# Norm sums of a forgetting attention from high and low squares, one slot later, and a reordered tail of the hybrid layers

**Profile.** How to read it: one execution, slowest core, us unless ns; L and a number is a source line. 1 busy time by engine, 2 the same in 40 slices (tenths; PEclk the granted TensorE clock), 3 DMA queues, 4 the chain that set the end, 5 groups by cost and what they waited for, 6 DMA issues and landing times.

```text
span 2770.7 us, 41751 instructions
## 1 busy us (share of the span) xinstructions
PE 2666.2 (96%) x17218; PEld 2109.2 (76%) x17218; DVE 1625.6 (59%) x2919; ACT 1158.9 (42%) x2016; POOL 9.4 (0%) x21
## 2 busy tenths in 40 slices
PE   7999999999999999999998899999999988999998
PEld 6777888877666788886886667888878766788886
DVE  6887646664555865667556755443465577533334
ACT  3654324234555432424546543221355466322222
POOL 0000000000000000000000000000000000000000
PEclk9999999999999999999999999999999999999999
DMA  8364555532221465553330024444433200223222
GB/s 307 117 219 135 190 178 184 177 128 84 70 76 61 130 204 192 188 197 109 107 129 3 3 69 130 136 149 147 142 129 107 84 3 8 94 99 99 94 97 84
DMA packets 92092, 336.40 MB, mean 121 GB/s; under 512 B 10480, under 2 KB 10736, under 8 KB 91776
## 3 DMA queue, kind: packets, MB, share of 16 engines
q1 hardware_dynamic: 86656, 314.87, 34.6%
q10 hardware_dynamic: 3936, 14.64, 1.5%
q0 software_dynamic: 1312, 4.23, 0.5%
HBM read 331.57 MB, written 2.13 MB: 120 GB/s over the span
## 4 chain that ended last, share of the span: by engine, by line
PE 83%; DVE 8%; ACT 6%; issue 2%; DMA 1%; DVEq 0%; ACTq 0%
PE bank L669 22%; PE bank L671 21%; PE bank L670 21%; PE bank L688 1%; PE bank L947 1%; PE bank L689 1%; PE bank L690 1%; PE bank L918 1%; PE bank L932 1%; ACT probs L2325 1%; PE bank L730 1%; PE bank L731 1%; PE bank L732 1%; DVE weights_low L1283 1%; DMA weight_ring<-stream 1%
## 5 line engine op out<-in xcount | busy, mean ns | idle before, releaser
L1283 DVE TENSOR_TENSOR weights_low<-weight_ring,weights_high 128x1024 fp32r<-128x1024 f32 x404 | 493.8, 1223 | 423.0 <-ACT weights_high L2056 422.5
L669 PE MATMUL bank<-in_high,weights_high 128*128 128x512 f32 x1800 | 706.6, 393 | 5.2 <-DVE in_low L1434 2.8
L671 PE MATMUL bank<-in_high,weights_low 128*128 128x512 f32 x1800 | 700.8, 389 | 0.0
L670 PE MATMUL bank<-in_low,weights_high 128*128 128x512 f32 x1800 | 700.8, 389 | 0.0
L2056 ACT ACTIVATE weights_high<-weight_ring 128x1024 fp32r<-128x1024 f32 x404 | 424.7, 1052 | 409.4 <-PE bank L671 309.7
L669 PEld LDWEIGHTS bank<-in_high,weights_high 128*128 128x128 f32 x1800 | 338.0, 188 | 80.9 <-DVE in_low L1434 5.1
L671 PEld LDWEIGHTS bank<-in_high,weights_low 128*128 128x128 f32 x1800 | 338.0, 188 | 70.8
L670 PEld LDWEIGHTS bank<-in_low,weights_high 128*128 128x128 f32 x1800 | 338.1, 188 | 69.8 <-issue 0.7
L669 PE MATMUL bank<-hidden_split,weights_high 128*128 128x512 f32 x896 | 349.5, 390 | 0.0
L671 PE MATMUL bank<-hidden_split,weights_low 128*128 128x512 f32 x896 | 348.6, 389 | 0.0
L670 PE MATMUL bank<-hidden_split,weights_high 128*128 128x512 f32 x896 | 348.6, 389 | 0.0
(11 more groups left out here) (395 smaller groups left out, 3342.3 us busy)
## 6 DMA issues: line engine op xcount, KB each, us to landing
weight_ring<-stream SPq DMA_DIRECT2D x596, 512.0 KB, 3.4
mixer_out<-cmp ACTq DMA_DIRECT2D x6, 1024.0 KB, 4.9
hidden<-forget_rows POOLq DMA_DIRECT2D x16, 256.0 KB, 3.6
residual<-x ACTq DMA_DIRECT2D x4, 512.0 KB, 8.2
mixer_out<-cmp SPq DMA_DIRECT2D x2, 1024.0 KB, 6.3
out<-mixer_out ACTq DMA_DIRECT2D x4, 512.0 KB, 2.7
constants<-consts ACTq DMA_DIRECT2D x1, 1821.5 KB, 10.5
silu_c<-c ACTq DMA_DIRECT2D x2, 512.0 KB, 4.5
```

Source lines behind the costliest of these rows:

```text
L669: pe.matmul(bank[:, :], WHI[:, z, cols], high, start=(k == 0), stop=False)
L670: pe.matmul(bank[:, :], WHI[:, z, cols], low, start=False, stop=False)
L671: ins = pe.matmul(bank[:, :], WLO[:, z, cols], high, start=False, stop=(k == ktiles - 1))
L1283: v.tensor_tensor(WLO[:, z, :], ring[:, n % RING, :], WHI[:, z, :].bitcast(F32), ALU.subtract).then_inc(*mark("weights_low", "low", n))
```

**Old kernel.**

- median of 3 runs: 2773.98 us (2769.49 to 2777.08)
- profiled execution: 2772.18 us, span 2770.7 us
- TensorE matmul busy: 2666.2 us (96% of the span)
- VectorE busy: 1625.6 us (59%)
- ScalarE busy: 1158.9 us (42%)
- mean granted TensorE clock: 0.997
- from 640 to 850 us (forgetting attention): TensorE busy: 202.45 of 210.00 us

**Computes.**

```python
def rms_norm(x, g):
    xf = x.astype(jnp.float32)
    y = xf * lax.rsqrt(jnp.mean(xf * xf, axis=-1, keepdims=True) + RMS_EPS)
    return (y * g.astype(jnp.float32)).astype(x.dtype)

def fox_attention(u, w_in, b_f, q_norm_g, k_norm_g, w_out):
    proj = u @ w_in
    q, k, v, g, fl = jnp.split(proj, [D_MODEL, 2 * D_MODEL, 3 * D_MODEL, 4 * D_MODEL], axis=-1)
    q = rms_norm(q.reshape(bn, sn, FOX_HEADS, FOX_HD), q_norm_g).transpose(0, 2, 1, 3) * (FOX_HD ** -0.5)
    k = rms_norm(k.reshape(bn, sn, FOX_HEADS, FOX_HD), k_norm_g).transpose(0, 2, 1, 3)
    ...
    for blk in range(sn // FOX_BLOCK):
        ...
        s = jnp.einsum('bhtd,bhsd->bhts', q[:, :, t0:t1], k[:, :, :t1]).astype(jnp.float32)
        s = s + f_cum[:, :, t0:t1, None] - f_cum[:, :, None, :t1]
        p = jax.nn.softmax(jnp.where(mask, s, -jnp.inf), axis=-1)
        outs.append(jnp.einsum('bhts,bhsd->bhtd', p.astype(v.dtype), v[:, :, :t1]))
    ...
    return (o * jax.nn.sigmoid(g)) @ w_out

def gated_delta_net(qkv, a, b, z, conv_w, A_log, dt_bias, norm_w):
    ...
    o = rms_norm_2(o, norm_w) * jax.nn.silu(z.reshape(B, S, H, dk).astype(f32))

def hybrid_layer(...):
    ...
    x = x + gt_m * (jnp.concatenate([o_a, o_b, o_c], axis=-1) @ w_out)
```

**Modification.** The square of a query or key tile is written twice, once in float32 and once rounded to fp32r (`fox_high`). VectorE writes their difference (`fox_low`). Two fp32r products with an fp32r copy of the constant matrix take the place of the float32 one. The query norm moves from slot `r` = 1, behind the product, to the start of the fill of slot 2; the key norm from slot 2 to the start of the fill of slot 3; the roots and the scalings move with them. In the hybrid layers, the norm sums of heads 0 and 1 move from the first fill of slot 32 to its last, that of head 2 joins head 3 in slot 33, and the second panel of the output projection is prepared in slot 32 instead of behind the attention.

```diff
@@ -471,6 +471,9 @@
     gla_banks = lambda hp: (B[4], B[5], B[2], B[3]) if hp == 0 else (B[6], B[7], B[4], B[5])
     NF = H[0:FOX_H, 31, :]
     QG = COL[:, 80:81]
+    fox_squares = lambda z: H[:, 8 + 2 * z, :]
+    fox_high, fox_low = (lambda z: HSPLIT[:, 1, 9 + z, :]), (lambda z: HSPLIT[:, 1, 11 + z, :])
+    FOX_MEAN = HSPLIT[:, 1, 13, 0:P]
     fox_tile = lambda hp, z: H[:, 4 * (hp % 2) + z, :]
 
     fox_bias = lambda hd: H[:, 20 + hd % 4, :]
@@ -594,7 +597,7 @@
     STEPS = {(1 + n // 2, n % 2): what for n, what in enumerate(delta_steps())}
     assert len(STEPS) == 2 * (HYB_SLOTS - 3)
 
-    NORM_HEADS = {(HYB_SLOTS - 2, 0): (0, 1), (HYB_SLOTS - 2, 1): (2,), (HYB_SLOTS - 1, 0): (3,)}
+    NORM_HEADS = {(HYB_SLOTS - 2, 1): (0, 1), (HYB_SLOTS - 1, 0): (2, 3)}
     norm_bank = lambda h: B[(0, 1, 6, 7)[h]]
     LATE = (0, 1, 2, 4, 5, 6, 7, 3)
     cols_half = lambda g: slice(256 * g, 256 * g + 256)
@@ -953,8 +956,10 @@
 
             def norm(hp, z):
                 bank = gemm_bank(("fnorm", hp, z))
-                pe.wait_ge(*at("fox_square", hp, z))
-                ins = pe.matmul(bank[:, :], const("mean64"), H[:, 8 + 2 * z, :], start=True, stop=True)
+                pe.wait_ge(*at("fox_mean_split"))
+                pe.wait_ge(*at("fox_square_low", hp, z))
+                pe.matmul(bank[:, :], FOX_MEAN, fox_high(z), start=True, stop=False)
+                ins = pe.matmul(bank[:, :], FOX_MEAN, fox_low(z), start=False, stop=True)
                 ins.then_inc(*mark("tensor_fox", "fox_mean", hp, z))
 
             def first_norms(i):
@@ -973,6 +978,8 @@
             def fill(d, part):
 
                 hp, r = d // 4 + 1, d % 4
+                if part == 0 and r > 1 and hp < KT:
+                    norm(hp, r - 2)
                 if part == 0 and hp < KT:
                     for name, of, a, b in FOX_FILL[r]:
                         gemm_some((name, hp + of), a, b)
@@ -984,9 +991,6 @@
                     ins = gemm_some(("fg", KT - 1), 2 * r, 2 * r + 2)
                     if r < 3:
                         ins.then_inc(*mark("tensor_fox", "fox_input_free", r))
-                if part == 1 and r in (1, 2) and hp < KT:
-                    norm(hp, r - 1)
-
             def out_free(d):
                 if d % 4 == 0:
                     if d == 0:
@@ -1699,6 +1703,13 @@
             prepare(ahead(("fv", 0, 3)))
             prepare(ahead(("fq", 0)))
             prepare(ahead(("fk", 0)))
+
+            def square_low(hp, z):
+                v.wait_ge(*at("fox_square", hp, z))
+                v.tensor_tensor(fox_low(z), fox_squares(z), fox_high(z).bitcast(F32), ALU.subtract).then_inc(
+                    *mark(sem, "fox_square_low", hp, z))
+            square_low(0, 0)
+            square_low(0, 1)
             prepare(ahead(("fv", 1, 1)))
             normed(0, 0)
             normed(0, 1)
@@ -1716,8 +1727,10 @@
                 if hp < KT:
                     if part == 0 and r != 2:
                         prepare(ahead((("fq", hp), ("fk", hp), None, ("fg", hp - 1))[r]))
+                    if part == 0 and r > 1:
+                        normed(hp, r - 2)
                     if part == 1 and r in (1, 2):
-                        normed(hp, r - 1)
+                        square_low(hp, r - 1)
                 elif part == 0 and r == 0:
                     prepare(ahead(("fg", KT - 1)))
                 elif hp == KT and part == 1 and r < 3:
@@ -1824,7 +1837,6 @@
                 v.wait_ge(*at("causal"))
             attention_and_delta(l)
             input_low(3, M[:, 3, :], ("hyb_high", l, 3), ("hyb_low", l, 3))
-            prepare(split_panels[hyb_turn(l) + 1] + 1)
             gate = hyb_mod(l, 2)
             for m in range(KT):
                 gated(("hyb_out", l, m), m, gate, ("x_new", "hyb", l, m))
@@ -1860,6 +1872,7 @@
                     delta_step(l, *STEPS[d, part])
                 if (d, part) == (HYB_SLOTS - 2, 0):
                     gated_half(l, 1)
+                    prepare(split_panels[hyb_turn(l) + 1] + 1)
                 if d == HYB_SLOTS - 1:
                     for h in (2 * part, 2 * part + 1):
                         v.wait_ge(*at("gdn_rms", l, h))
@@ -2357,7 +2370,8 @@
                 key, tile = ("fk" if z else "fq", hp), fox_tile(hp, z)
                 evict(key, tile)
                 s.wait_ge(*at("evicted", key))
-                s.activation(H[:, 8 + 2 * z, :], tile, ACT.Square).then_inc(*mark(sem, "fox_square", hp, z))
+                s.activation(fox_squares(z), tile, ACT.Square).then_inc(*step(sem))
+                s.activation(fox_high(z), tile, ACT.Square).then_inc(*mark(sem, "fox_square", hp, z))
 
             def root(hp, z):
                 s.wait_ge(*at("fox_mean", hp, z))
@@ -2376,6 +2390,7 @@
                 s.activation(gt, gt, ACT.Ln, bias=1.0).then_inc(*step(sem))
                 s.wait_ge(*last(sem))
                 s.activation(gt, gt, ACT.Exp, scale=-1.0).then_inc(*mark(sem, "fox_gate", hp))
+            s.activation(FOX_MEAN, const("mean64"), ACT.Copy).then_inc(*mark(sem, "fox_mean_split"))
             raw(0, 0)
             raw(0, 1)
             prepare(ahead(("fv", 1, 1)))
@@ -2385,6 +2400,8 @@
 
             def fill(d, part):
                 hp, r = d // 4 + 1, d % 4
+                if part == 0 and r > 1 and hp < KT:
+                    root(hp, r - 2)
                 if part == 0 and r == 3 and hp <= KT:
                     gate(hp - 1)
                 if hp < KT:
@@ -2396,8 +2413,6 @@
                             prepare(ahead(("fk", hp)))
                         elif r == 2:
                             raw(hp, 1)
-                    elif r in (1, 2):
-                        root(hp, r - 1)
                 elif hp == KT and part == 0 and r < 3:
                     if r == 0:
                         prepare(ahead(("fg", KT - 1)))
@@ -2571,6 +2585,8 @@
                     s.activation(bege, bege, ACT.Exp).then_inc(*mark("scalar_gdn", "gdn_exp", l))
                 if (d, part) in STEPS:
                     delta_step(l, *STEPS[d, part])
+                if (d, part) == (HYB_SLOTS - 2, 0):
+                    prepare(split_panels[hyb_turn(l) + 1] + 1)
                 for h in NORM_HEADS.get((d, part), ()):
                     s.wait_ge(*at("gdn_norm", l, h))
                     inv_sqrt("scalar_gdn", norm_bank(h), 1e-6, ulo(4 + h), ("gdn_rms", l, h), scale=1.0 / P)
```

**Estimate beforehand.** TensorE was taken to set the pace in the forgetting attention. From 2774 us: plus 12 (query norms), key norms zero, minus 0.8 (first two norms), minus 4 (hybrid layers), gives 2781; stated as 2780 us, range 2766 to 2789.

**After the run.** The kernel needs nearly the same time, 0.38% more.

The changed kernel takes 2781.26 us (median of 7 runs, 2779.63 to 2788.49) against 2773.98 us before. The estimated ratio is 1.0038 with a 95% interval of 1.0026 to 1.005: slower by 0.4%, some 10 us. The quotient of the two medians is 1.0026, some 7 us, at the lower end of that interval. The profiled execution took 2784.67 us, with a span of 2783.2 us, 12.5 us more than the span before.

What follows compares the result with a forecast made beforehand.

Steps and rivals of the forecast that it cites:

- The product on TensorE: Norm sums on TensorE: two rounded products instead of plain f32 save about 0.4 us each, 6.5 us over sixteen norms.
- The query norm: Forgetting attention: the new subtraction follows the weight subtraction and scalings on VectorE, losing about 1.7 us per pair, 12 us for seven.
- The key norm: Forgetting attention: later slot eaten by query root, second square and subtraction; old wait roughly returns, less saved product: zero, ±4 us.
- the forecast's terms for the attention: Forgetting attention: 12 us lost at query norms, zero at key norms, 0.8 us won at the first two norms.
- The hybrid layers: Hybrid layers: norm sums leave TensorE's idle place and the second output projection's panel comes earlier: about 2 us each, 4 us both.
- The way to the other side: Slot of distance covers both inputs: 7.6 us wait gone, 6.5 us products and 4 us hybrid won, 2756 us; faster 0.16.

**Why the prediction was right, and where it was not.**

The main cause of the slowdown is the split of the squares. The sum over high and low squares needs a second square on ScalarE and a subtraction on VectorE, and TensorE stands still for it: 18.7 us of waits where the single square had cost 7.6, and a half clock after each of the longer ones. With the new places kept and one float32 product of one square put back, no query wait is left and the kernel took 2765.85 us, ratio 0.9973 to the kernel before; the whole change has 1.0038. The difference is the price of the split: 18 us by the two ratios, 14 us by the medians (each against the runs of the kernel before beside it), and 19.7 us in the attention stage of the profiled executions.

**The product on TensorE: right.** The forecast took 0.4 us off each norm. In the traces the float32 sum held TensorE for 0.86 to 0.93 us and the two products hold it for 0.53 (from 700.70 to the next product at 701.23), some 0.35 less, 5.6 us over sixteen norms. The saving is real and smaller than what it costs elsewhere.

**The query norm: right.** It was to lose 1.7 us per pair, 12 us for seven, because the new subtraction comes behind the weight panel and the scalings. The wait measured 2.09 us in six pairs and 2.76 in the first; less 0.35 for the product that is 1.74 us per pair and 12.8 us in all. That the order on VectorE is the reason was shown by putting the subtraction ahead of the weight panel: the query wait went to nothing.

**The key norm: the size came out differently, by way of the clock.** It was to stay as it was, give or take 4 us. In the changed kernel its wait fell from 1.14 to 0.48 us (7.6 to 3.4 over seven pairs), with the product's saving 6.7 us less. That is not the gain of the slot by which the sum now stands later: TensorE comes late, since it ran the key projection at half clock. When filler products, whose result nobody reads, ran in the query wait and kept the clock up, the key wait was 1.17 us, the old 1.14 back, and the forecast holds to within 3 us.

**What the sum left out: the clock.** The forecast priced the standstill at its own length. After each 2.1 us wait the four tiles of the key projection took 4.43 us instead of 2.96, 1.47 us more, 10.3 us for seven pairs. Some of that is taken back by the shorter key wait; what remains was measured with filler products in the wait: 2775.18 us instead of 2781.26, so about 6 us of the loss are the clock's (7.0 in the stage). This missing cost and the unforeseen gain at the key norm cancel only in part: the forecast's terms for the attention add up to 11.2 us, and the stage grew by 14.4. With the hybrid layers, the measured stages come to some 12.6 us, where the forecast had 7. That 2780 us lies so close to the median of 2781.26 is luck to that extent: the median rose by only 7.3 us, the estimated ratio means 10, and why the whole rose by less than its stages no run shows.

**The hybrid layers: the sign right, the size too large.** Forecast 2 us a layer, 4 us in all, because the norm sums leave the place of a wait and the weight panel is ready earlier. Both waits, 1.37 us for the square and 0.61 us for the panel, did go. But from the square of the delta net's output to the second output projection each layer won only 0.9 us, 15.6 to 14.7; in the trace the first projection now waits 0.93 us for its inputs where it waited 0.48, which takes back a part. With the attention part alone the kernel took 2785.63 us, in the same sense, though the intervals are too wide for a size.

**The way to the other side: it did not come, but half of it exists.** The forecast named the case that the later slot covers the inputs of both norms, with the end at 2756 us. For a single square it almost does: the query's wait is gone and the key's is 0.5 us, and the kernel took 2765.85 us. For split squares it does not, and two rearrangements show why. With the query's subtraction ahead of the weight panel the wait moved to the key norm (2.68 us a pair, 18.8 us in all), and the kernel took 2780.55 us. With both norm sums behind pieces of the projections the clock stayed up, and the wait moved in part: to the key tile's eviction, the copy that frees the bank in which the next projection accumulates, and to the next scores (12.4 us in all). That kernel took 2769.79 us, ratio 0.9987 (0.9978 to 0.9996): a little less than before the change, but more than the single float32 product in the new places.

The move itself helps the split as well: with two products in the old places the waits were 30.8 us and the kernel took 2804.17 us.

What stays open: how far the order with the norm sums behind pieces of the projections could go with banks that do not meet the key's eviction. That was not tried.

**What to carry to other kernels.**

A cheaper product is worth its saving only if its inputs are ready as early; before replacing one, follow the new input through every queue it must pass, and count the work that stands in front of it on the engine that makes the last piece. Moving one instruction forward in a queue can simply move the wait to the next place that the same chain feeds, so look at both ends of the chain. And price a standstill of TensorE with what follows it: where a short wait repeats in each turn of a loop, useless products in it can be cheaper than silence, and less input work cheaper than both.

**What the hardware showed that was not expected.**

Waits of about 2 us, in a stretch where TensorE was otherwise busy, were enough for a lower clock: the granted clock fell behind waits of 2.09 us (the changed kernel), 2.68 us (the subtraction first) and 3.12 us (two products in the old places), and a stretch of 1.2 GHz followed in which products came every 0.43 us instead of 0.23. It stayed at 1.00 behind waits of 1.14 us (the kernel before), 1.17 us (fillers) and 1.3 us (norms behind the projections). The length of the wait alone does not decide it: with the subtraction first, the clock also stayed at 1.00 behind the 2.75 us of the first pair. Keeping TensorE busy for the same 2.1 us with products that nobody reads kept the clock at 1.00 and saved about 6 us of 2781.
